# Sixteen more tokens of the expert layer taken off the dense path: 368 dense columns instead of 384

**Profile.** One profiled execution on the slowest core, in us unless ns is written; L12 is line 12 of the kernel. 1 busy time (PEld: TensorE's weight loads), 2 busy tenths in 40 slices (PEclk: granted clock), 3 DMA queues, 4 the chain that ended last, 5 costly groups with the idle time before them and its releaser, 6 DMA issues.

```text
span 2450.2 us, 35776 instructions
## 1 busy us (share of the span) xinstructions
PE 2403.5 (98%) x12860; PEld 2161.6 (88%) x12860; DVE 1553.5 (63%) x2778; ACT 942.4 (38%) x1491; POOL 1227.2 (50%) x680
## 2 busy tenths in 40 slices
PE   7999999999999999999999999999999999999998
PEld 4878887899999999999999999997767888888887
DVE  5269435799978888789999998884257225322201
ACT  4473433334445555333333333342253223322322
POOL 3305443347888888565555554434303544444443
PEclk9999999999999999999999999999999999999999
DMA  7227423337967887899999999953202332232231
GB/s 282 75 113 274 165 89 123 101 116 269 315 205 247 277 283 276 308 389 405 407 400 402 406 400 375 338 193 109 89 10 78 105 99 97 86 103 94 94 103 69
DMA packets 175658, 512.62 MB, mean 209 GB/s; under 512 B 17408, under 2 KB 71040, under 8 KB 174272
## 3 DMA queue, kind: packets, MB, share of 16 engines
q1 hardware_dynamic: 121008, 346.86, 40.5%
q0 software_dynamic: 38416, 142.36, 14.9%
q10 hardware_dynamic: 16128, 22.03, 2.4%
HBM read 459.80 MB, written 51.38 MB: 209 GB/s over the span
## 4 chain that ended last, share of the span: by engine, by line
PE 89%; DVE 6%; issue 2%; ACT 2%; DMA 1%; POOL 0%; SPq 0%; ACTq 0%; DVEq 0%; POOLq 0%
PE bank L1311 21%; PE bank L1312 21%; PE bank L1313 21%; PE pair L1313 6%; PE pair L1312 6%; PE pair L1311 6%; PE pair L1654 2%; DMA wraw<-in_w 1%; PE pair L1452 1%; PE bank L1491 1%; PE bank L1478 1%; PE bank L1813 1%; PE pair L1603 1%; DVE GS L2343 0%; ACT whi L803 0%
## 5 line engine op out<-in xcount | busy, mean ns | idle before, releaser
L667 POOL TENSOR_TENSOR wlo<-wraw,whi 128x1024 fp32r<-128x1024 f32 x307 | 747.6, 2438 | 794.7 <-ACT whi L803 794.0
L803 ACT ACTIVATE whi<-wraw 128x1024 fp32r<-128x1024 f32 x456 | 482.1, 1058 | 722.4 <-PE pair L1313 438.2
L1311 PE MATMUL bank<-HH,whi 128*128 128x512 f32 (+1 forms) x2048 | 745.7, 364 | 11.8 <-DMA T<-in_keys 2.9
L1312 PE MATMUL bank<-HL,whi 128*128 128x512 f32 (+1 forms) x2048 | 741.0, 362 | 0.0
L1313 PE MATMUL bank<-HH,wlo 128*128 128x512 f32 (+1 forms) x2048 | 740.9, 362 | 0.0
L1311 PEld LDWEIGHTS bank<-HH,whi 128*128 128x128 f32 x2048 | 384.6, 188 | 58.0 <-issue 6.6
L1313 PEld LDWEIGHTS bank<-HH,wlo 128*128 128x128 f32 x2048 | 384.4, 188 | 40.3
L1312 PEld LDWEIGHTS bank<-HL,whi 128*128 128x128 f32 x2048 | 384.6, 188 | 39.4 <-issue 0.5
L727 POOL DMA_INDIRECT VROW<-in_w,which x128 | 203.9, 1593 | 242.8 <-DVE YROW L2422 222.4
L720 POOL DMA_INDIRECT X<-in_u_rows,which x128 | 166.9, 1304 | 77.4 <-DVE dots L2216 48.8
L2361 DVE TENSOR_TENSOR wlo<-wraw,whi 128x1024 fp32r<-128x1024 f32 x149 | 181.7, 1220 | 17.6 <-ACT whi L803 17.4
(11 more groups left out here) (420 smaller groups left out, 3765.3 us busy)
## 6 DMA issues: line engine op xcount, KB each, us to landing
wraw<-in_w SPq DMA_DIRECT2D x456, 512.0 KB
gate_dram<-GS SPq DMA_DIRECT2D x24, 1024.0 KB
GJ<-gate_dram SPq DMA_DIRECT2D x32, 768.0 KB
act_dram<-actb ACTq DMA_DIRECT2D x112, 192.0 KB
AJ<-act_dram SPq DMA_DIRECT2D x112, 192.0 KB
adaw<-in_ada SPq DMA_DIRECT2D x32, 512.0 KB
ada<-in_ada SPq DMA_DIRECT2D x16, 512.0 KB, 14.8
NB<-in_nab POOLq DMA_DIRECT2D x4, 1024.0 KB
```

What stands on the lines that cost most here:

```text
L667: nc.gpsimd.tensor_tensor(wlo[:, slot, :, :].rearrange("p k c -> p (k c)"), wraw[:, slot, :, :].rearrange("p k c -> p (k c)"), whi[:, slot ...
L803: nc.scalar.activation(whi[:, slot, :, :].rearrange("p k c -> p (k c)"), wraw[:, slot, :, :].rearrange("p k c -> p (k c)"), ACT.Copy).then ...
L1311: pe.matmul(out_, ah, bh, start=first, stop=False, **kw)
L1312: pe.matmul(out_, ah, bl, start=False, stop=False, **kw)
```

**Old kernel.**

- median of 3 runs: 2455.27 us
- the profiled execution: 2452.38 us, span 2450.2 us
- granted TensorE clock: 0.999 of full speed
- PE, PE weight load, DVE: 98%, 88%, 63% of the span
- ACT, POOL: 38%, 50%
- DMA: 512.62 MB, mean 209 GB/s

**Reference program.**

```
q = (xb @ wq).reshape(PEER_BLOCK, PEER_HEADS, 2, PEER_HALF)
s = jnp.einsum('thpd,hpkd->thpk', q, sub_keys).astype(jnp.float32)
s_top, i_top = lax.top_k(s, PEER_TOPK)
... (the 16 best of 16 x 16 sums of the two halves, and their expert numbers)
g = jax.nn.softmax(best_s, axis=-1)
act = jax.nn.gelu(jnp.einsum('thkd,td->thk', expert_u[experts], xb).astype(jnp.float32))
wgt = (g * act).astype(xb.dtype)
return jnp.einsum('thk,thkd->td', wgt, expert_v[experts])
```

**Change tried.** Sixteen tokens more, the last of the third block (368 to 383), leave the dense path; `SD` is 368. As there are 16 of them with 128 experts each, their rows are laid out as 16 more fetches of 128 rows: partition (t, s) holds token t's experts 16 s to 16 s + 15, so a token has eight partitions (`FS = 8`). The numbers go through memory to turn them into this layout (`few_dram`), the gates too. The tokens' features are repeated eight times (ACT), turned into rows by 16 products on PE after the first two U tiles, and copied to `few_x` by ACT later. DVE does 144 dot products and 144 row products; every seventh V tile has a second row product, into `YFEW`. At the end eight products with `few_pick` (partition to token) add `YFEW` to the banks, between V tiles 124 and 125. Columns 368 to 383 of the activations are set to zero for V. The gate stage has 60 tiles and 92 steps, a dot product in every third step; the tail has 28 tiles; 96 dot products are done before V; the block of the 16 tokens comes second in the top-k; POOL makes two more low parts (`FETCH_AT`) before it waits for the first row numbers.

```diff
-SD = TD * P
+FT = 16
+FS = P // FT
+SD = TD * P - FT
-ORDER = (TD, *range(TD))
+ORDER = (TD, TD - 1, *range(TD - 1))
-GATE_TILES = 64
+GATE_TILES = 60
-FETCH_AT = 11
+FETCH_AT = 13
-PSUM_DOTS = TOP_DOTS + STEPS // 4
-U_DOTS = 86
-V_DOT_TILES = [j for j in range(P) if j % 16 in (1, 3, 5, 8, 10, 12, 14)][:P - U_DOTS]
-ACTS = (60, 105, P)
+GATE_DOT = 3
+PSUM_DOTS = TOP_DOTS + STEPS // GATE_DOT
+U_DOTS = 96
+DOTS = P + FT
+V_DOT_TILES = [9 * m // 4 + 1 for m in range(48)][:DOTS - U_DOTS]
+ACTS = (60, 100, 116, P)
+V_ROWS = [k for j in range(P) for k in ((j, P + (j + 1) // (FS - 1) - 1) if (j + 1) % (FS - 1) == 0 and (j + 1) // (FS - 1) <= FT else (j,))]
...
+        few_x = T[:, 6:8, :].rearrange("p a b -> p (a b)")
+        few_tok = T[:, 0:4, :].rearrange("p (a k) (b c) -> p a (k b) c", a=2, c=P)
+        YFEW = T[:, 0:2, :].rearrange("p a b -> p (a b)")
...  SP, after the loads of the lead
+            sp.wait_ge(rows_known, 2)
+            sp.dma_start(few_dram.rearrange("w t c -> t w c"), rows_of[few_tokens, :, :]).then_inc(few_out, 16)
+            sp.wait_ge(few_out, 48)
+            sp.dma_start(few[:, :, :], few_dram.rearrange("w t (s f) -> (t s) w f", f=FT)).then_inc(few_in, 16)
...
-            load_v(24, 0)
-            sp.wait_ge(dot_done, P)
+            for i in range(24, 28):
+                load_v(i, i % 2, stored=i + 1 < KEPT // 4)
+            sp.wait_ge(dot_done, DOTS)
             sp.dma_start(X[:, :, :], x_dram[:, :, :]).then_inc(x_moved, 16)
...  POOL, gate steps and V
-                if q >= 8 and q % 4 == 0:
+                if q >= 2 * GATE_DOT and q % GATE_DOT == 0:
                     fetch_u(fetched)
-            for k in range(P):
-                fetch_v(k)
+            for n, k in enumerate(V_ROWS):
+                fetch_v(n)
...  ACT
+            for part, tokens in enumerate((HH, HL)):
+                ins = nc.scalar.activation(few_tok[:, part, :, :].rearrange("p k (t s) -> p k t s", s=FS),
+                                           bc(tokens[:, :, SD:TD * P].bitcast(F32), 3, FS), ACT.Copy)
+            act.wait_ge(sc_done, 18)
+            nc.scalar.activation(few_x, pair[0][:, :, :].rearrange("p b s -> p (b s)"), ACT.Copy).then_inc(sc_evac, 1)
...  PE
+            for u in range(2):
+                u_tile(G0["U"] + u, u)
+            pe.wait_ge(sc_evac, 18)
+            for kb in range(KB):
+                for part in range(2):
+                    mm = pe.matmul(bank[4 + kb // 4][:, kb % 4 * P:(kb % 4 + 1) * P], few_tok[:, part, kb, :], ident[:, :],
+                                   start=(part == 0), stop=(part == 1))
...
+            pe.wait_ge(row_added, V_ROWS.index(DOTS - 1) + 1)
+            for kb in range(KB):
+                pe.matmul(bank[kb][:, SD:TD * P], YFEW[:, kb * P:(kb + 1) * P], few_pick[:, :], start=False, stop=False,
+                          skip_group_check=True)
...  DVE, after the second top-k
+            first, second = seli[:, TD - 1, :], selj[:, TD - 1, :]
+            nc.vector.scalar_tensor_tensor(rows_of[:, 0, :], first, float(P), second, ALU.mult, ALU.add)
+            then(nc.vector.scalar_tensor_tensor(hot, second, float(P), first, ALU.mult, ALU.add))
+            nc.vector.tensor_scalar(rows_of[:, 1, :], hot, float(G0["V"] * P), None, ALU.add).then_inc(rows_known, 1)
...  DVE, V
+                row_add(j)
+                if added[0] < len(V_ROWS) and V_ROWS[added[0]] >= P:
+                    row_add(V_ROWS[added[0]])
```

More of the change, by code:

```diff
@@ L336, in build @@
         ring_in = [sem(f"ring_in{s}") for s in range(R)]
-        ada1_in = [sem(f"ada1_in{a}" + "_or_gates" * (a < 2)) for a in range(8)]
+        ada1_in = [sem(f"ada1_in{a}" + ("_or_gates" if a < 2 else "_or_few" if a < 6 else "")) for a in range(8)]
         gates_in = ada1_in[0:2]
+        few_out, few_in, few_gate_out, few_gate_in = ada1_in[2:6]
         ada_used = sem("ada_used")
@@ L493, in key_blocks, with units, dot_column @@
             return (t, t + 1, 4, 5) if t < 3 else (3, 0, 4, 5)
+        def units(n):
+            return min(8 * GATE_TILES * n // STEPS, 8 * GATE_TILES)
+        def dot_column(m):
+            return m if m < PSUM_DOTS else P + m - PSUM_DOTS if m < PSUM_DOTS + FT else m - FT
         def token_block(n):
@@ L768, in _ @@
             fetched = U_DOTS + R
-            for k in range(P):
-                fetch_v(k)
-                if fetched < P and k - R in V_DOT_TILES:
+            for n, k in enumerate(V_ROWS):
+                fetch_v(n)
+                if fetched < DOTS and k - R in V_DOT_TILES:
                     fetch_u(fetched)
@@ L1051, in gate_tile @@
                 act_tile(m, u % 4, 16 * (m // 2))
+            ahead(G0["U"], 4 * GATE_IT)
             for n in range(STEPS + 2):
-                v_, part = n // 3, n % 3
-                if part == 0 and n < STEPS:
-                    ahead(G0["U"], 4 * GATE_IT + 2 * v_)
                 for h in range(2 * n - 4, 2 * n - 2):
@@ L1059, in _ @@
                         gate_high(h, 64 * (h // 64) if h % 32 == 0 and h >= 64 else None)
-                if part == 1 and n < STEPS:
-                    gate_tile(2 * v_)
-                    ahead(G0["U"], 4 * GATE_IT + 2 * v_ + 1)
-                if part == 2 and n < STEPS:
-                    gate_tile(2 * v_ + 1)
+                for u in range(units(n) // 8, units(n + 1) // 8):
+                    gate_tile(u)
+                    if u < GATE_TILES - 1:
+                        ahead(G0["U"], 4 * GATE_IT + u + 1)
             with act.Fori(GATE_IT + GATE_TILES // 4, KEPT // 4) as i:
@@ L1631, in u_tile @@
                 u_blocks(g, slot, range(KB))
-            with pe.Fori(0, LEAD_IT) as i:
+            for u in range(2):
[5 more added lines that the diff above has]
+                                   start=(part == 0), stop=(part == 1))
+            mm.then_inc(sc_done, 1)
+            for u in range(2, 4):
+                u_tile(G0["U"] + u, u)
+            with pe.Fori(1, LEAD_IT) as i:
                 for u in range(4):
@@ L1660, in _ @@
             for n in range(STEPS):
-                for unit in range(16 * n // 3, 16 * (n + 1) // 3):
+                for unit in range(units(n), units(n + 1)):
                     u = unit // 8
```

139 lines of the change are left out of this document (94 added, 45 removed).

**Forecast.** PE, busy 98% of the span, was taken as the bound, with DMA deciding V. Lead -0.5, gate stage and tail -13.2, V -1.6 sum to -15.3 us on 2452.4: 2437, forecast as 2440 for the runs' median; range 2423 to 2461.

**After the run.** The kernel now needs 0.88% less time.

The changed kernel takes 2431.98 us (median of 4 runs, 2430.69 to 2434.22), the kernel before 2453.66 in the same series: a ratio of 0.9912, 95% interval 0.9895 to 0.9929, 21.7 us less. The forecast was 2440, with a range of 2423 to 2461. The profiled execution took 2430.69 us, its span 2428.8 (2450.2 before), so the stages can be set side by side.

| stretch, us | before | after | forecast change | measured |
|---|---|---|---|---|
| to the last token block's products | 514.6 | 516.5 | 0 | +1.9 |
| lead, to the first transpose | 167.4 | 166.4 | -0.5 | -1.0 |
| transposes and gate stage, to the last gate product | 322.9 | 295.1 | -25.4 | -27.8 |
| tail, to the first V product | 101.7 | 112.2 | +12.2 | +10.5 |
| V, to the start of its last `bank<-WH` product | 530.2 | 524.3 | -1.6 | -5.9 |

The account below looks back on a forecast made before the run.

Parts of the forecast that it names:

- Matmuls: PE everywhere: 368 columns take 166.7 ns instead of 173.4, a tile of 24 takes 4.00 us instead of 4.16.
- Lead: U tiles 0 to 38: DVE's gates limit PE, gain 0.5 us; bounds a gain of 3.9 and a loss of 6.
- The row list: Lead, DVE: three small operations for the 16 tokens, 0.8 us, plus 0.8 us for meeting POOL's subtractions.
- The 1.2 us for which PE stood idle: Lead: PE's wait for a low part POOL made late should go, as POOL makes two more before its wait.
- Gate stage and tail: Transposes to first V tile: 424.4 us becomes 411.2, gain 13.2 us, bounds 2 and 18.
- The stalls of the gate stage: Gate stage: stalls raised from 5.5 to 8.5 us (bounds 4 and 20) on 284.2, giving 292.7 us.
- V: V stage: DMA decides, 410 GB/s, first 112 tiles unchanged at 465.7 us; gain 1.6 us, bounds +17.5 and -20.
- what lies ahead: V, first 112 tiles: data asked for ahead takes 4.5 us off the DMA time at 410 GB/s.
- The gathering products: End of V: eight products with the gathering matrix cost 0.2 to 1.8 us, taken as 1.0.
- B: Rival in V: DMA has room for 430 GB/s, V gains 17.5 instead of 1.6 us, total 2424; chance 0.22.
- C: Rival in V: DVE's order keeps the rate at 396 GB/s, V loses 19.7 us, total 2461; chance 0.20.
- D: Rival: gate stage turns DVE- and POOL-bound, stalls 20 us, lead blocks again (+3), total 2455; chance 0.12.

Follow-up runs that it names:

- kernel 1: Changed kernel, but from the fifth V tile only 64 of 368 columns of each stored activation are loaded; 2417.81 us, ratio 0.9859.
- kernel 11: Changed kernel, but POOL makes 11 and not 13 low parts of U before waiting for the row numbers; 2433.75 us, ratio 0.9928.
- 7: Changed kernel with 36 instead of 30 gate-step dot products, 107 before V, added V rows after every 7.6 tiles; 2425.14 us, ratio 0.9885.
- kernel 9: Changed kernel with 36 instead of 30 gate-step dot products, 102 before V, added V rows after every 7.6 tiles; 2424.54 us, ratio 0.9890.
- 2: Changed kernel, but V's 16 additional row products work on 64 of 1024 columns, rows still fetched whole; 2431.25 us, ratio 0.9912.
- 4: Changed kernel with 4 of the 16 products that turn the repeated tokens into rows; 2429.22 us, ratio 0.9905.
- 6: Changed kernel with 101 instead of 96 dot products before V (five more in the tail), V's rows spread evenly; 2429.94 us, ratio 0.9904.
- 8: Changed kernel with 36 gate-step dot products, 104 before V, V rows respread, 8 instead of 11 dots in the last top-k block; 2434.16 us, ratio 0.9917.
- 3: Changed kernel without the 16 additional rows of V, neither fetched nor multiplied; 2416.91 us, ratio 0.9855.
- 5: Changed kernel with 8 instead of 11 dot products in the last top-k block, three moved to the U tail; 2441.80 us, ratio 0.9954.

**Why the prediction was right, and where its steps were off.**

The span came out 6 us under the forecast: 0.5 by the lead, 4.1 by gate stage and tail and 4.3 by V, less 2.9 in the first and the last row of the table, where no change was put.

**Matmuls.** 166.7 ns and 4.00 us a tile: kernel 1's V gives 500.9 us/3000 = 167.0 ns. Right.

**Lead.** Its shape was right: the new products took 3.5 us (32 records from 528.04 to 531.53), PE then waits 3.07 us for DVE, the gain is 1.0 us where 0.5 was put. The terms inside were luck. The row list costs 2.4 us of DVE, not 0.8 and 0.8, and the 7.46 us block of the earlier trace rows shrank to 3.65 while others appeared; which operation is held changes with shifts of 0.2 us, and the bounds (a gain of 3.9, a loss of 6) say it better than the value. The 1.2 us for which PE stood idle were to go too: that wait went, and kernel 11 brings it back, but in the changed kernel it is worth nothing, as DVE is later there.

**Gate stage and tail.** Gained 17.3 us (27.8 less 10.5), where 13.2 was put. The stalls of the gate stage were mis-sized: 290.4 us against 284.2 ideal is 6.2, not 8.5, and 1.4 of it (0.28 of 5.14 us) is work that the low clock after the wait left over, which the sum didn't have. DVE at 91 and POOL at 95% of a step cost nothing that 84 and 88% had not; kernels 7 and 9 go to 93 and 96% and still don't pay. The tail has no stall (111.9 us for 28 tiles), where 1.6 was carried over.

**V.** The mechanism was right, the size not. Forecast: 410 GB/s and no change in 112 tiles, 465.7 us. Measured over the first 460 us: 411 GB/s. PE had 13 tiles at 4.00 between tile 112 and 1604.2, so the 112 tiles took 462 us, 4.12 a tile and not the 4.15 to 4.25 that were put. The term that was off is what lies ahead: 411 GB/s x 462 us = 189.9 MB against 192.8 in the sum, so 2.9 MB and not 4.5 us x 410 GB/s = 1.8 fell outside those tiles. The gathering products took 1.7 us (1604.17 to 1605.9), put at 1.0. Unforeseen: the 1.2 us that PE waited for DVE's `YROW` before the last products are gone.

**Rivals.** B needed 430 GB/s: no stretch of 50 us in these kernels shows more than 419 and none of 10 us more than 427, and kernel 1 shows that V would have gone at PE's pace with fewer bytes. What was said against B, that a share of 1.03 looks full, was no ground: kernel 1 has 1.01 at 390 GB/s with nothing waiting. The Trainium skill's 435 GB/s (DMA: Bandwidth & Descriptors, "Where 436 GB/s comes from") was not reached here. C (396 GB/s) and D (gate stage over 300) didn't come.

What stays open: why the wait of 3.1 us at the transposes lowers the clock in some kernels (0.72 over 6 us in the changed one, 2, 4, 6 and 9, gate stage 294.3 to 295.1; 0.50 in 11; 0.72 behind a wait of 2.7 us in 8) and not in others (1.00 in 1, 3 and 7; 292.7 to 293.6); and why ACT's gelus are late in kernel 9's tail and not in the changed kernel's, with as many rows.

**What to carry to other kernels.**

When a change saves work on the busiest engine, add up the bytes of each stage at its new pace, over all stages that share full queues: moving a transfer within them is worth nothing, moving it to a stage with room is. Before trusting a DVE operation's price beside a busy POOL, see whether it reads two SBUF tiles: its price is then between its own time and a row of POOL's instructions, and a PSUM copy of the small operand takes the lottery away. Less work on an engine can make a stage longer, if that work was what kept another engine's blocks apart.

**What was not expected of the hardware.**

A DVE operation of 0.7 us with two SBUF operands took 8.1 to 10.4 us beside back-to-back subtractions on POOL (kernels 5 and 8), passing three or four of their ends. The DMA engines' busy share was 1.01 at a rate that left no one waiting (390 GB/s, kernel 1) and 1.02 at 413 GB/s, where PE stood for data (kernel 2). A wait of PE of 3.1 us cost 1.4 us more by half the clock in the changed kernel, and nothing more in kernels 1, 3 and 7.
